# Moving two row scalings and one copy from ScalarE to VectorE, and one score step forward on TensorE, where scan meets attention

**Trace summary.** How to read it: one execution, slowest core, us unless ns; L and a number is a source line. 1 busy time by engine, 2 the same in 40 slices (tenths; PEclk the granted TensorE clock), 3 DMA queues, 4 the chain that set the end, 5 groups by cost and what they waited for, 6 DMA issues and landing times.

```text
span 888.9 us, 17243 instructions; the slowest of 8 cores (882.6 to 888.9 us)
## 1 busy us (share of the span) xinstructions
PE 794.3 (89%) x5682; PEld 429.1 (48%) x5682; DVE 573.2 (64%) x904; ACT 572.0 (64%) x1023; POOL 243.7 (27%) x265
## 2 busy tenths in 40 slices
PE   3889999999876899999999999999986689999994
PEld 0334455444544566664444445543553456665441
DVE  1488777765789456544857577767478846554486
ACT  3682487745489899993432148765458889998342
POOL 0010000057698100005710000006769710000570
PEclk9899999999979799999999999999989899999997
DMA  7993203200000593008970220320000079200055
GB/s 193 297 209 47 37 1 42 36 25 1 1 1 2 116 230 131 3 1 146 246 160 2 36 36 1 42 36 23 1 1 1 2 150 250 78 1 2 3 188 190
DMA packets 46240, 66.05 MB, mean 74 GB/s; under 512 B 5286, under 2 KB 23258, under 8 KB 46138
## 3 DMA queue, kind: packets, MB, share of 16 engines
q1 hardware_dynamic: 27290, 47.71, 18.1%
q0 software_dynamic: 18000, 16.89, 13.9%
q10 hardware_dynamic: 864, 0.35, 0.2%
HBM read 64.74 MB, written 17.45 MB: 92 GB/s over the span
## 4 chain that ended last, share of the span: by engine, by line
PE 70%; DVE 9%; ACT 8%; issue 6%; POOL 2%; DMA 2%; SPq 2%; DVEq 0%; ACTq 0%; POOLq 0%
PE psa L397 24%; PE psa L760 12%; PE psa L695 9%; PE psa L715 5%; PE psa L649 4%; PE psa L509 4%; DMA xT_sb<-xT 2%; PE psa L678 2%; PE psa L421 2%; ACT xn_sb L887 1%; SPq L1491 1%; PE psa L683 1%; DVE xn_sb L1241 1%; PE psa L492 1%; POOL xT_sb L1403 1%
## 5 line engine op out<-in xcount | busy, mean ns | idle before, releaser
L397 PE MATMUL psa<-xn_sb,ring 128*128 128x512 bf16 (+1 forms) x1112 | 248.0, 379 | 1.9 <-ACT scr_sb L837 1.9
L397 PEld LDWEIGHTS psa<-xn_sb,ring 128*128 128x128 bf16 (+1 forms) x1112 | 107.7, 98 | 129.6 <-issue 8.9
L887 ACT ACTIVATE xn_sb<-psa 128x1024 bf16<-128x1024 f32 (+2 forms) x160 | 138.2, 894 | 9.0 <-PE psa L698 3.6
L1334 POOL DMA_DIRECT2D ring<-w_in x12 | 10.7, 894 | 398.0 <-PE psa L397 243.3
L1078 DVE SCALAR_TENSOR_TENSOR scr_sb<-scr_sb,vec_sb 128x1024 f32<-128x1024 f32 x72 | 92.1, 1284 | 26.3 <-ACT scr_sb L837 21.0
L791 ACT ACTIVATE xn_sb<-xT_sb 128x512 bf16<-128x512 f32 x96 | 58.7, 627 | 76.9 <-DVE xT_sb L1298 69.8
L887 ACT ACTIVATE ring<-psa 128x1024 bf16<-128x1024 f32 (+1 forms) x80 | 71.5, 894 | 6.1 <-PE psa L695 3.0
L695 PE MATMUL psa<-xn_sb,scr_sb 128*128 128x512 bf16 (+1 forms) x240 | 67.8, 364 | 3.1 <-DVE xn_sb L1241 1.1
L695 PE MATMUL psa<-xn_sb,ring 128*128 128x512 bf16 (+1 forms) x240 | 64.3, 346 | 4.2 <-DVE xn_sb L1241 1.7
L1298 DVE TENSOR_TENSOR xT_sb<-xT_sb,psa 128x512 f32<-128x512 f32 x64 | 43.4, 683 | 36.6 <-PE psa L760 36.6
L1035 DVE SCALAR_TENSOR_TENSOR xn_sb<-xT_sb,vec_sb,scr_sb 128x512 bf16<-128x512 f32 x64 | 45.6, 774 | 30.3 <-ACT scr_sb L800 30.1
(11 more groups left out here) (190 smaller groups left out, 1502.6 us busy)
## 6 DMA issues: line engine op xcount, KB each, us to landing
xT_sb<-xT SPq DMA_DIRECT2D x64, 256.0 KB, 13.5
x1T<-xT_sb SPq DMA_DIRECT2D x32, 256.0 KB, 9.0
xT_sb<-x1T SPq DMA_DIRECT2D x32, 256.0 KB, 15.1
outT<-xT_sb SPq DMA_DIRECT2D x32, 256.0 KB, 2.9
yT_sb<-w_in SPq DMA_DIRECT2D x8, 512.0 KB, 16.0
ring<-w_in POOLq DMA_DIRECT2D x4, 1024.0 KB, 17.5
ring<-w_in POOLq DMA_DIRECT2D x4, 768.0 KB, 8.7
ring<-w_out POOLq DMA_DIRECT2D x2, 1024.0 KB, 20.3
```

The source lines that it names most:

```text
L397: ins = pe.matmul(ps[psi][0:m, :], lhsT=W(s, kc, c0, m), rhs=XN(tb, kc), start=kc == 0, stop=kc == 7)
L887: act.activation(out=PT(p)[:, 0:w], in_=psa[:, scores_in(p):scores_in(p) + w], func=AF.Exp, scale=scale).then_inc(*p_act.did(l, p))
```

**Old kernel.**

- median of 3 runs: 890.06 us (889.24 to 890.45)
- the profiled execution's own time: 890.47 us
- its span, slowest core (core 0), first to last instruction: 888.9 us
- spans of the 8 cores: 882.6 to 888.9 us
- busy: TensorE (PE), weight loads (PEld): 794.3 us (89%), 429.1 us (48%)
- busy: VectorE (DVE), ScalarE (ACT), GpSimd (POOL): 573.2 us (64%), 572.0 us (64%), 243.7 us (27%)
- chain that ended last: PE 70%, DVE 9%, ACT 8%, issue 6%, POOL 2%, DMA 2%, SP queue 2%

**Task.**

```python
def ssd_branch(...):                      # 16 chunks of 128 tokens, 6 heads of 64
    ...
    y = ssd_chunked(xh, dt, a, bh, ch) + xh * d_skip.astype(f32)[:, None]
    g = (y * jax.nn.silu(s_z)).reshape(b, s, SSD_GROUPS, D_SSD // SSD_GROUPS)   # 2 groups of 192
    g = rmsnorm(g, norm_g.reshape(SSD_GROUPS, D_SSD // SSD_GROUPS), SSD_NORM_EPS)
    return g.reshape(b, s, D_SSD)

def causal_block_attention(q_nope, q_rope, k_nope, k_rope, v):   # 6 heads, 2048 tokens
    ...
        sc = (einsum(qn, k_nope) + einsum(qr, k_rope)) * scale
        pr = softmax(where(mask, sc, -inf), axis=-1)
        return einsum(pr, v)
```

**Change tried.** For chunks 14 and 15 the two ScalarE scalings (line 925) become one VectorE multiply with a broadcast row factor, `scale_last`; the copy of values tile 15 out of PSUM goes from ScalarE to VectorE; on TensorE `turn1(13)` is put ahead of `values(15)`, and `scores_qk(2)` is issued at the end of the seam with its two waits, ahead of `pv(0)` instead of behind it. `scores_qk(3)` stays behind `pv(0)`, now without a wait.

```diff
@@ tensor: turn1, ssd
-                on.wait_ge(*gn_act.at(l, c))
+                on.wait_ge(*(gn_act if c < 14 else gv_ok).at(l, c))
...
                 scores_qk(l, 1)
+                turn1(l, 13)
                 values(15)
-                turn1(l, 13)
                 turn1(l, 14)
+                on.wait_ge(*yv_ok.at(l, 13))
+                on.wait_ge(*v_dve.at(l, 15))
+                scores_qk(l, 2)
@@ tensor: attention
                     if p == 0:
                         pv(p)
-                        on.wait_ge(*yv_ok.at(l, 13))
-                        on.wait_ge(*v_act.at(l, 15))
-                    for n in range(p, len(P)):
+                    for n in range(max(p, 3), len(P)):
                         if issued_at[n] == p:
                             scores_qk(l, n)
@@ scalar: ssd
-                    for kt in values_at(c) if c < 17 else []:
+                    for kt in values_at(c) if c < 16 else []:
...
-                    if 0 <= k < 16:
+                    if 0 <= k < 14:
                         on.wait_ge(*gn_act.at(l, k, "rs"))
@@ vector: ssd
-                for c in (12, 13, 14):
-                    out(l, c)
+                out(l, 12)
+                scale_last(l, 14)
+                out(l, 13)
+                on.wait_ge(*v_mm.at(l, 15))
+                dve.tensor_copy(out=V(15).rearrange("p (h e) -> p h e", e=66)[:, :, 0:64],
+                                in_=ps[2][:, 0:384].rearrange("p (h e) -> p h e", e=64)).then_inc(*v_dve.did(l, 15))
+                out(l, 14)
+                scale_last(l, 15)
+
+            def scale_last(l, c):
+                on.wait_ge(*gn_act.at(l, c, "rs"))
+                y = XS(c).rearrange("p (g e) -> p g e", g=2)
+                dve.tensor_tensor(out=y, in0=y, in1=SM["rs"][:, 2 * c:2 * c + 2].unsqueeze(2).to_broadcast([128, 2, 192]),
+                                  op=ALU.mult).then_inc(*gv_ok.did(l, c))
```

More of the change, by code:

```diff
@@ L201, in build @@
         dl_ok, gn_act, y_turn, yb_ok, g_ok, yv_ok = sig("decay"), sig("gnorm"), sig("y_turn"), sig("yb"), sig("gated"), sig("yb_odd")
+        gv_ok = sig("gnorm_last")
         mt_ok, y_dve, sm_ok = sig("mt"), sig("y_dve"), sig("state_decayed")
@@ L213, in build @@
                 sq_ok, sq_sum, nsum, rstd_ok, xn_ok, pA, a_act, a_dve, dt_raw, dt_act, dt_dve, cs_mm, cv_mm, cv_act, cv_dve, cv_out,
-                tr0_mm, xs_ok, bk_ok, z_mm, z_act, rows_st, rows_ok, load_ck, xd_ok, t_ok, dm_mm, cb_mm, ssd_mm, dl_ok, gn_act, y_turn, yb_ok, g_ok, yv_ok, mt_ok,
+                tr0_mm, xs_ok, bk_ok, z_mm, z_act, rows_st, rows_ok, load_ck, xd_ok, t_ok, dm_mm, cb_mm, ssd_mm, dl_ok, gn_act, y_turn, yb_ok, g_ok, yv_ok, gv_ok, mt_ok,
                 y_dve, sm_ok, x1_st, c_mm, c_act, cn_mm, cn_act, rope_dve, rope_act, c_dve,
```

**After the run.** The kernel now needs 0.6% less time.

The changed kernel takes **885.06 us** (six runs, 882.46 to 886.28) against 890.13 us of the kernel before on the same chip, a ratio of **0.994 (95% interval 0.9924 to 0.9955)**. The profiled execution took 886.28 us, with a span of 884.7 us on core 0. Executions in which the cores of a die got a lower clock and took some per cent longer are left out of all medians and ratios.

A forecast was written before the change was run, and what follows sets the result against it. TensorE, busy 89% of the span, was taken as the bound, losing time at seams to a 2 us hole and slow clock. Gains 3.35 and 2.1, 5.45, taken as 5.2, gave 885.3, less 0.4: 885.0 us; range 883.3 to 888.0.

The forecast's parts named there:

- ScalarE's path: Layer 0's seam: chunk 15's copy and scalings leave ScalarE, 1.06 us, so probs(0) starts at 291.44.
- VectorE and TensorE's order: Layer 0's seam: VectorE product and copy 0.56 us each; scores_qk(2) at 292.05 ahead of pv(0); hole 2.0 to 0.5 us.
- The wait that was to take the place of the one removed: Rival at the seam: scores_qk(2) holds pv(0), no gain if it starts 1.6 us later; 890.0 us, chance 0.07.
- The clock: Layer 0's seam: TensorE's clock rises between 291.3 and 294.5, middle 292.9, instead of 299.6; work from pv(0) on halves.
- the mark: Seam's end, the exponential pair from which ACT runs full; layer 0 forecast 296.65 against 300.40, a gain of 3.75 us.
- The sum of the seams: Both layers' seams: middle gains 3.35 and 2.1 us, 5.45 in all, taken as 5.2 for the slowest core.
- 6.6 to 7.4 us behind the gate in both layers: Sign of being right: where the mark should stand behind the end of GpSimd's gate of chunk 15.
- The DMAs: turn1(15) releases loads of x and weights about 2 us sooner; effect bounded by 0 and 0.
- The rule against it: At scale_last(14) DVE and POOL hinder each other: gate ends 0.26 to 0.44 us later; port rival 886.0 us, chance 0.09.
- The clock that rises no sooner: Rival at the seams: layer 0 gains 1.6 us, layer 1 0.8 to 1.6; 887.4 us, chance 0.25.
- the slower clock: Rival in the seam's dense work: clock stays low longer, another 6.0 us stretch costs 3.0; 892.9 us, chance 0.04.
- the attention behind it longer: Sign of being wrong: the mark comes earlier in the seams but the attention behind them takes longer; no size given.

The follow-up runs named there:

- the run with unread products: Kernel before plus four unread 512-column products between turn1(14) and pv(0), against the kernel before: 885.97 us, ratio 0.9949.
- loads in groups: Changed kernel with SP's 32 loads of x in four groups over the attention, against the kernel before: 884.73 us (0.9938), again 884.96 us (0.9941).
- the filled change: Changed kernel plus three unread products, two ahead of turn 12 and one ahead of step 2's scores, against the kernel before: 886.32 us, ratio 0.9949.
- before with groups: Kernel before with its reload of x in the same four groups, against the kernel before: 889.86 us, ratio 0.9988.

**Why the prediction was right, and where it was not.**

**The time** (885.0 forecast, 885.06 measured) came out by two errors that cancel, which is luck: the gain at the seams was larger than forecast, and something that was costed at 0 was not 0. (The forecast's last step, 885.3 less 0.4, gives 884.9.)

**ScalarE's path** went as forecast: `probs(0)` 1.39 us behind the gate's end, against "about 1.4". Chunk 14's scaling is worth nothing, as forecast, and the run that undid it alone shows it. The copy's part was read as 0.37 of 1.06, and it pushes `probs(0)` by 0.37 in the run that put it back.

**VectorE and TensorE's order** hold to a few hundredths: in layer 0 `scale_last` 0.55 (0.56 taken; `scale_last(14)` of layer 1 takes 0.70, inside the range kept), `out(13)` at 290.88 (290.89), step 2's scores at 292.05 (292.05), `pv(0)` at 292.86 (292.90), the hole 0.32 us (0.5). The wait that was to take the place of the one removed did not: its rival is refuted by these rows.

**The clock** rose at 293.5, inside the forecast's 291.3 to 294.5 and 0.6 behind its middle, and the mark of layer 0 is at 296.70 against 296.65. That agreement is luck in part: the gate ended 0.24 later and the clock rose 0.6 later than assumed, and the mark was no later, as ScalarE's own chain, more than TensorE's, sets it (6.40 us behind the gate's end here, 6.07 on the four cores where the clock rose at least 0.7 us earlier). That the clock carries more than half of the gain, and not only the hole, is what the run with unread products confirms. An early rise does not settle it, though: with a hole of 1.73 us in the run of the filled change the clock was up at first and fell in the dense part.

**The sum of the seams was mis-sized.** Forecast: the middle 5.45, taken as 5.2 "since the time is that of the slowest of eight cores". Measured: 6.38 by the mark on core 0, 6.50 on the mean of the cores (layer 0 3.55 where the middle was 3.35, layer 1 2.95 where it was 2.1). Layer 1 was given 6.6 us from the gate's end to the mark, as layer 0; it takes 6.07, since the clock there is back at 706.5, in time for everything behind `probs(0)`, and ScalarE sets the pace: it waits only once until the mark, 0.26 us. So the sign "6.6 to 7.4 us behind the gate in both layers" was missed on the low side. And the cut for the slowest core was wrong: before, the cores' marks lay between 8.8 and 10.4, and in this profile all lie between 6.07 and 6.40. "Less luck" there is (marks near 7.5 on three cores, profiled again), but the kernel before had it too and lost more by it.

**The DMAs were mis-costed.** The prediction bounded them by 0 and 0, "as no instruction of the seam reads them". That is true of their data. But layer 1's attention became 0.92 us longer on the mean: 1.5 to 2.6 on cores 0, 3 and 4, which pause, and some 0.24 to 0.4 on the others. With the loads in groups the pauses are gone, and 0.2 to 0.3 of the mean stay (99.77 and 99.84 us), so the early loads account for some 0.7 and not for all of it. The argument looked at readers of the tiles only; the bound should have been open upwards.

**The rule against it** was worth what the middle said: the gate ends 0.26 us later in layer 0 and 0.13 in layer 1. The prediction had 0.3 of it hidden. In layer 1 it is not: the mark follows on most cores at 6.07 to 6.13 behind the gate's end with and without `scale_last(14)` beside the gate, so the 0.13 goes through. In layer 0 the run without it has its marks later behind the gate, 6.26 and more, and gains nothing. The medians cannot tell 0.1 to 0.3 us. `scale_last(14)` held the two SBUF operands until 289.45, 0.41 behind the gate's start, and the gate lost 0.26. The Trainium skill, SBUF — State Buffer, "Who interferes with whom", calls the shared port pair an exclusive lock; the trace agrees that the two engines meet, but the gate lost less than the whole overlap, and in layer 1 both lost: the gate 0.13 and `scale_last(14)`, which took 0.70, some 0.15.

**The rivals.** The clock that rises no sooner, the slower clock and the wait replaced did not come. What "would show it wrong" had the right line: "the attention behind it longer". That came true in layer 1, with a size that the higher seam gain covered. A further 0.5 to 0.7 us between the layers, which the changed kernel and both runs of the groups show (308.4 to 308.7 us in row four of the table, against 307.9 and 307.7 in the kernel before and before with groups), is not explained. Nor is the last row, 0.96 us longer here and 0.55 in the second profile of the changed kernel (70.85).

**What to carry to other kernels.**

When TensorE is at 1.2 GHz at a seam, price a removed wait twice: by its own length, and by what the work behind it gains if the clock is up when that starts; here 0.89 us of scalings put back on ScalarE cost 0.89 us with the clock up and 2.4 to 3.55 us without. Find out with a few unread products what the clock alone is worth before moving work between engines (here 3.85 of the seams' 6.50 us). And when an edit releases big loads earlier, look at every stall marked "issue" in the stretch where they now run, not only at who reads their data.

**What the runs showed of the hardware.**

- Four products a layer that nobody reads, in a place where TensorE is idle anyway, took 3.85 us off the two seams and the time from 890.46 to 885.97 us (0.9949): the granted clock is at 1.00 when the dense work starts in all sixteen seams, where it was at 0.50 in all sixteen.
- A higher clock early can lower it later: TensorE finishes sooner, stands idle longer (1.73 us ahead of `pv(0)`, where the same seam of the changed kernel has 0.41), and the granted clock falls to 0.50 in the dense work behind, from 705.1 to 708.5. Ten of twelve seams with such a hole show it, and two do not.
- TensorE can stand for "issue" for 1.0 to 3.0 us with its operands there, until 2.2 to 2.5 us behind the start of a 16 KB instruction read, beside DMA engines that are 92% busy with another queue; with the loads in groups the read started at least 5.8 us ahead of the same product, and no core stopped.
